# Another order of small steps ahead of the first scan turn

**Profiler page.** One profiled execution on the slowest core, in us unless ns is written; L12 is line 12 of the kernel. 1 busy time (PEld: TensorE's weight loads), 2 busy tenths in 40 slices (PEclk: granted clock), 3 DMA queues, 4 the chain that ended last, 5 costly groups with the idle time before them and its releaser, 6 DMA issues.

```text
span 2190.5 us, 30992 instructions
## 1 busy us (share of the span) xinstructions
PE 2081.5 (95%) x12246; PEld 1826.0 (83%) x12246; DVE 1388.9 (63%) x1775; ACT 1103.3 (50%) x1468; POOL 52.5 (2%) x60
## 2 busy tenths in 40 slices
PE   4889999999999998999999999999899999999996
PEld 3668888878889987899998788888789888998785
DVE  4774575557775656466676566667764755776555
ACT  5852455544443444344456667666444444775432
POOL 0000000000000000000000000001000000000001
PEclk8889999999999999999999899999999999999998
DMA  9942553338785565355555455555544455335552
GB/s 347 332 178 97 174 172 116 109 114 274 271 283 198 187 217 163 116 175 187 171 179 181 146 192 185 179 191 173 204 156 152 153 188 177 116 115 173 192 192 77
DMA packets 204807, 394.56 MB, mean 180 GB/s; under 512 B 6791, under 2 KB 25981, under 8 KB 202269
## 3 DMA queue, kind: packets, MB, share of 16 engines
q1 hardware_dynamic: 200736, 371.88, 50.8%
q0 software_dynamic: 2304, 15.30, 1.8%
q10 hardware_dynamic: 1660, 5.90, 0.7%
HBM read 390.89 MB, written 2.16 MB: 179 GB/s over the span
## 4 chain that ended last, share of the span: by engine, by line
PE 87%; DVE 6%; ACT 3%; DMA 2%; issue 2%; ACTq 0%; DVEq 0%; SPq 0%
PE ps L1919 13%; PE ps L1921 13%; PE ps L1920 12%; PE ps L1939 9%; PE ps L1931 8%; PE ps L1933 8%; PE ps L1932 8%; PE ps L1940 5%; DVE w_lo L1073 2%; ACT w_hi L467 2%; DMA tables<-in_tables 1%; PE ps L2124 1%; PE ps L2102 1%; DVE tables L1426 1%; PE ps L2310 1%
## 5 line engine op out<-in xcount | busy, mean ns | idle before, releaser
L1073 DVE TENSOR_TENSOR w_lo<-raw,w_hi 128x1024 fp32r<-128x1024 f32 (+1 forms) x676 | 813.1, 1221 | 622.1 <-ACT w_hi L467 620.7
L467 ACT ACTIVATE w_hi<-raw 128x1024 fp32r<-128x1024 f32 (+1 forms) x676 | 699.6, 1051 | 681.3 <-PE ps L1921 346.0
L1931 PE MATMUL ps<-act,w_hi 128*128 128x256 f32 x1152 | 332.6, 289 | 4.1 <-DVE w_lo L1073 3.2
L1933 PE MATMUL ps<-act,w_lo 128*128 128x256 f32 x1152 | 325.9, 283 | 0.0
L1932 PE MATMUL ps<-act,w_hi 128*128 128x256 f32 x1152 | 325.8, 283 | 0.0
L1939 PE MATMUL ps<-act,w_hi 128*128 128x512 f32 x896 | 316.1, 398 | 4.5 <-DVE w_lo L1073 3.2
L1919 PE MATMUL ps<-w_hi,act 128*128 128x512 f32 (+1 forms) x640 | 252.6, 395 | 8.3 <-issue 7.4
L1940 PE MATMUL ps<-act,w_lo 128*128 128x256 f32 x896 | 250.9, 280 | 0.0
L1921 PE MATMUL ps<-w_hi,act 128*128 128x512 f32 (+1 forms) x640 | 248.2, 388 | 0.0
L1920 PE MATMUL ps<-w_lo,act 128*128 128x512 f32 (+1 forms) x640 | 248.1, 388 | 0.0
L1919 PE MATMUL ps<-w_hi,gated 128*128 128x512 f32 x576 | 226.6, 393 | 2.3 <-DVE gated L1766 1.4
(11 more groups left out here) (289 smaller groups left out, 2809.2 us busy)
## 6 DMA issues: line engine op xcount, KB each, us to landing
raw<-in_ssd_w_in SPq DMA_DIRECT2D x80, 1024.0 KB, 5.2
raw<-in_w_in SPq DMA_DIRECT2D x72, 1024.0 KB, 5.3
raw<-in_w_ada SPq DMA_DIRECT2D x48, 1024.0 KB, 5.9
raw<-in_dsa_w_in SPq DMA_DIRECT2D x36, 1024.0 KB, 5.0
raw<-in_ssd_w_out SPq DMA_DIRECT2D x32, 1024.0 KB, 5.0
raw<-in_dsa_w_out SPq DMA_DIRECT2D x32, 1024.0 KB, 5.1
raw<-in_w_out SPq DMA_DIRECT2D x16, 1024.0 KB, 5.1
raw<-in_w_proj_a SPq DMA_DIRECT2D x12, 1024.0 KB, 5.1
```

What stands on the lines that cost most here:

```text
L467: e.activation(w_hi[:, nth(u) % SPLIT, :, :w], raw[:, t % RAW, 2 * h:2 * h + 2, :w], ACT.Copy).then_inc(hi_done, 1)
L1073: e.tensor_tensor(w_lo[:, slot, :, :w], raw[:, t % RAW, 2 * h:2 * h + 2, :w], w_hi[:, slot, :, :w].bitcast(F32), ALU.subtract).then_inc(lo ...
L1931: e.matmul(o, wh, hi, start=first and f % 2 == 0, stop=False, skip_group_check=True)
L1933: ins = e.matmul(o, wl, hi, start=False, stop=last and f % 2 == 1, skip_group_check=True)
```

**Starting point.**

| | us |
|---|---|
| median of three runs | 2195.86 |
| profiled execution, its time | 2192.14 |
| its span | 2190.5 |
| TensorE busy | 2081.5 (95%) |
| VectorE busy | 1388.9 (63%) |
| ScalarE busy | 1103.3 (50%) |
| share of TensorE in the chain that ended last | 87% |

**Reference program.**

```python
z, xbc, dt = split(x @ w_in)
xbc = silu(causal_conv(xbc)); xs, bm, cm = split(xbc)
dt = softplus(dt + dt_bias); a = -exp(a_log)
decay = exp(segsum(dt * a))                 # 256 x 256, lower triangle
y = einsum(cm, bm, decay, xs * dt) + d_skip * xs
yg = y * silu(z)
yg = yg * rsqrt(mean(yg * yg) + 1e-6) * norm_g
out = yg @ w_out
```

**Modification.** On ScalarE the Sqrt table is loaded by a one-element root behind z_silu(0); the root stands directly behind the squares and the scaling directly behind the next split; the 16 differences of group 1 are divided 4, 6, 6 in place of 4, 4, 8. On VectorE the gating stands ahead of the split of ZO+4, and mean and reciprocal directly behind it, ahead of the splits of ZO+5 to ZO+7.

```diff
 # ScalarE
             splits(Z0 + 4, 8)
             z_silu(ready("ssd_z", 0))
+            sqrt_table()
             splits(ZO + 4, 1)
             y_squares(0)
+            y_root(0)
             splits(ZO + 5, 1)
-            y_root(0)
+            y_scale(0)
             differences(1, 0, 4)
             splits(ZO + 6, 1)
-            y_scale(0)
-            differences(1, 4, 4)
+            differences(1, 4, 6)
             splits(ZO + 7, 1)
-            differences(1, 8, 8)
+            differences(1, 10, 6)
 # VectorE
             masked(0, 0)
             masked(0, 1)
             splits(Z0 + 8, 4)
+            y_gated(0)
             splits(ZO + 4, 1)
-            y_gated(0)
-            splits(ZO + 5, 1)
             y_mean(0)
+            y_rstd(0)
             e.wait_ge(S["x_scaled"], 1)
-            splits(ZO + 6, 1)
-            y_rstd(0)
-            splits(ZO + 7, 1)
+            splits(ZO + 5, 3)
```

**Forecast.** The prediction took TensorE to bound the kernel, waiting before the first scan turn on a ScalarE and VectorE chain; decay and product 6.1 us sooner gave 2195.86 - 6.1 = 2189.7 us, range 2185.5 to 2192.4.

**After the run.** About level: a run takes 0.3% less time than it did.

| | before | after |
|---|---|---|
| median, us (7 runs each) | 2195.16 | 2187.59 |
| lowest to highest, us | 2190.41 to 2195.95 | 2185.08 to 2189.82 |
| profiled execution's span, us | 2190.5 | 2185.9 |
| TensorE busy, us | 2081.5 | 2079.7 |

The ratio is 0.997 (95% interval 0.9959 to 0.9982): 0.3% faster, 6.6 us of 2195.16, with 4.0 to 9.0 in the interval. The two medians are 7.6 us apart; the ratio, which is estimated from all runs, is the measure here. Applied to the 2195.86 us that the prediction started from, it gives 2189.3 us.

The account below looks back on a forecast made before the run.

Parts of the forecast that it names:

- The wait of the transposes goes: Before the first scan turn: y is ready near 1198.9 us, so TensorE's idle time of some 5.5 us disappears.
- The decay starts 6.1 us sooner: ScalarE, ahead of the first turn's product: decay starts near 1208.0 us in place of 1214.10, 6.1 us sooner.
- The product stands 10.2 us behind the decay: First turn on TensorE: product stays 10.2 us behind the decay's start, so near 1218.2 us; its wait grows to about 4.
- The gain of the product lasts to the end: From the first turn's product on, TensorE alone is the chain, so the 6.1 us last to the end: 2189.7 us.
- The strongest counter-case: TensorE around the longer second wait: half speed some 12 us beyond the roughly 10 gives 6.1 us back, 2196 us.
- The better case: TensorE's slow stretch of roughly 10 us at the second wait shrinks: up to 5 us more gained.

Follow-up runs that it names:

- the change, scaling last: Kernel after the change, with ScalarE scaling y behind the last of the 16 differences, just ahead of the decay; ratio to before 0.9966, median 2187.7 us.

**Why the prediction was right, and what it left out.**

**Main cause.** Gating y ahead of the split, and the root and the scaling directly behind the squares, started the decay of group 1 6.8 us sooner (16.71 us behind TensorE's first z unit of the turn, from which all positions here count, in place of 23.53). The decay is what the masked product on TensorE, the one that gives y of group 1, waits for through VectorE. TensorE's waits in the turn fell from 5.49 + 2.23 = 7.72 us to 3.46, its time at half speed from 15.1 us to 12.3, and turn 2 (dated by its product of B and C) came 5.86 us sooner; the measured gain of the whole kernel is 6.6 us (4.0 to 9.0). With the transposes as early as after the change but the decay held back by 5.94 us of idle copies, the gain was gone (2.9 us slower than before); with the transposes waiting 4.81 us and the decay early, it was all there (7.5 us faster, 5.3 to 9.9).

Gating ahead of the split, alone, started the decay 3.43 us sooner. The other 3.4 us come with the rest of the new order. In the profile of that kernel, between the split and the decay, ScalarE still waits 1.80 us for the reciprocal ahead of the scaling and loads the Sqrt table for 1.28; with the whole change neither is there. These two sizes are read from the rows and were not tried one by one.

What the turn hands on can be counted from any of the profiles: half speed costs half of the time spent at it (a product that takes 0.23 us takes 0.43 there), and waits cost what they last.

| kernel | decay starts | waits of TensorE | at half speed | waits + half | turn 2 |
|---|---|---|---|---|---|
| before | 23.53 | 5.49 + 2.23 | 15.1 | 15.3 | 71.31 |
| gating ahead, alone | 20.10 | 2.05 + 4.58 | 12.7 | 13.0 | 69.02 |
| the change | 16.71 | 0 + 3.46 | 12.3 | 9.6 | 65.45 |
| the change, decay held back | 22.70 | 0 + 9.44 | 13.1 | 16.0 | 71.78 |
| the change, scaling last | 17.75 | 4.81 + 0 | 2.8 | 6.2 | 62.25 |

(Microseconds; positions behind the first z unit of turn 1. Last column less the one before it: 55.8 to 56.1 in every row.)

**The wait of the transposes goes.** The forecast was that y is scaled before TensorE gets to its transposes. Right: they started at 11.5 us (1200.44 - 1188.91) with no wait, at 17.2 before.

**The decay starts 6.1 us sooner,** was the next step. Right in kind, 6.82 in size. The mis-sized term is ScalarE's sum from the split to the decay: 14.5 us was forecast, 13.79 was measured (1191.83 to 1205.62). It added full durations, but consecutive instructions overlap: six differences from 1199.11 for 2.17 us end at 1201.28, and the next split starts at 1201.18.

The page "ScalarE: Activation LUTs" of the Trainium skill, section "What ACT_TABLE_LOAD costs", gives about 1.28 us for a table load and about 1.38 more for a drain. The trace agrees with the first (1.28 us) and not with the second: the differences end at 1204.31, the Exp load runs from 1204.33, and the decay starts at 1205.62. The early Sqrt load by itself is worth nothing in the order before: with it alone decay and product stood at 23.54 and 33.76 us as before, as the root then waited 1.37 us for the mean.

**The product stands 10.2 us behind the decay.** Right wherever it waited: 10.22 with the change, 10.21 with the gating alone and with the decay held back. After the change these 10.22 us are the first half of the decay (1.50) and 8.53 us of VectorE without a pause, from the masking at 1207.21 over the weighting and one split to the low parts of y, which end at 1215.74; the hops take the rest. The forecast of about 4 us for its wait came out at 3.46.

**The gain of the product lasts to the end,** as TensorE alone makes the chain from there on, was the last step. It was incomplete. The product started 6.83 us sooner but turn 2 came only 5.86 sooner: the product ran at half speed from its first to its last multiplication, 10.47 us in place of 8.63. The forecast took the product's start for what sets the end. With the scaling last it started 2.7 us later than with the change and yet turn 2 came 3.2 us sooner: TensorE didn't wait just ahead of the product there, and the product ran at full speed. In the other five profiles it waited there, and the product ran at half speed, in part (before, and with the Sqrt load moved alone) or whole. The two misses here, 0.7 us too little ahead of the product and 1.0 us too much behind it, nearly cancel: 5.86 against 6.1. That the size fits so well is luck in part.

**The strongest counter-case** was half speed behind the longer second wait lasting some 12 us longer, which would have given the 6.1 us back. The second stretch grew, from 10.1 to 12.3 us, which costs 1.1 us, but the first one of 5.0 us vanished, which saves 2.5.

**The better case** was up to 5 us more, if the second slow stretch shrinks. It did not with the change. With the scaling last it vanished, and turn 2 came 9.06 us sooner than before (62.25 in place of 71.31), but the whole kernel took 2187.7 us, against 2187.59 with the change: whether the further 3.2 us last to the end is not shown.

**What to carry to other kernels.**

Where an engine waits twice in one turn, find the chain behind the second wait before counting the first: removing the first wait alone only moved it to the second place (5.49 + 2.23 us became 9.44). Small steps on which a long chain hangs, such as a gating and a mean, belong ahead of bulk work that isn't yet due. A sum for TensorE is its waits plus half of the time at half speed, and in these profiles the time at half speed depended on which wait was left, more than on its length.

**What was not expected of the hardware.**

The length of a half-speed stretch did not follow the length of the wait ahead of it. Behind the waits of 5.49 and 4.81 us before the transposes it lasted 5.0 and 2.8 us and ended among the z units. Behind waits of 3.46, 4.58 and 9.44 us before the masked product it lasted 12.3, 12.7 and 13.1 us (1215.84 to 1228.12, 1221.21 to 1233.9 and 1224.55 to 1237.6): through all of the product, and into the output units. Of two short waits, the one of 2.05 us before the transposes (gating ahead, alone) had no half speed behind it, and the one of 2.23 us before the product (kernel before) had 10.1 us, from 2.0 us into the product on. Why is open. The two levels are plain in the rows: 0.50 of full speed (1.2 GHz) from 1220 to 1230 us with the decay held back, 1.00 (2.4 GHz) from 1220 to 1230 with the scaling last. The Trainium skill, "TensorE: Matmul & The Clock Gate", section "What's actually happening", names just these two states, and the traces agree.

The 7.52 us by which turn 2 stood ahead in the profile after (5.86, and 1.66 from before the change acts) shrank to 7.4 at the last transposes of the scan (1554.36 and 1547.00) and to 4.6 at the end of the span. Part of that lies behind the wait at the layer norm, which both kernels share: from there to the transposes of the next layer TensorE took 52.67 us before (1591.60 to 1644.27) and 53.81 after (1584.22 to 1638.03), with more products at half speed; single profiles differ by such stretches. The odd one is the profile before: from turn 2 to the end of the span it took 928.6 us, the one after 931.5, and those of the four experiments 932.0 to 932.7, also that with only the Sqrt load moved, whose turn was as before. So the shrinking points at that one profile rather than at the change. The ratio of the runs is the figure for the whole kernel and the turn that for the mechanism.
